# Layer norm inside its two neighbouring products, first weights fetched one stage early, and four heads run as one pipeline

**Profiler page.** The page is one execution under the profiler, slowest core; times in us unless marked ns, Lnnn a source line. Parts: engine busy times, 40 slices in busy tenths (PEclk is TensorE's granted clock), DMA queues, the critical chain, the costliest instruction groups (busy, mean ns, idle before and its releaser), DMA issues. The chain is left out here.

```text
span 5435.9 us, 43521 instructions
## 1 busy us (share of the span) xinstructions
PE 4848.3 (89%) x16224; PEld 2483.1 (46%) x16224; DVE 2699.4 (50%) x3760; ACT 1042.0 (19%) x1548; POOL 356.0 (7%) x242
## 2 busy tenths in 40 slices
PE   8988787899999898888977869988999988999996
PEld 3434443344444343343643324435888843444442
DVE  6545643735555431223534342554344355756767
ACT  1003331100001002343221110223334321110101
POOL 0014401000000000001220000000000010000000
PEclk9999998999999898888989989997999989999998
DMA  2221202211111222112122022444121021111112
GB/s 98 80 100 35 82 35 97 78 39 47 47 39 62 81 84 60 43 34 81 55 94 102 16 81 100 158 146 106 36 52 48 20 101 63 41 45 47 43 43 77
DMA packets 191861, 366.19 MB, mean 67 GB/s; under 512 B 102975, under 2 KB 104527, under 8 KB 190888
## 3 DMA queue, kind: packets, MB, share of 16 engines
q1 hardware_dynamic: 175576, 319.39, 17.5%
q0 software_dynamic: 8016, 29.36, 1.5%
q10 hardware_dynamic: 8064, 14.68, 0.7%
HBM read 264.65 MB, written 98.73 MB: 67 GB/s over the span
## 5 line engine op out<-in xcount | busy, mean ns | idle before, releaser
L157 PE MATMUL mlp_bank<-mlp_u,mlp_s 128*128 128x512 f32 x864 | 380.6, 596 | 5.4 <-DVEq L241 5.4
L157 PE MATMUL p_bank<-p_t,p_s 128*128 128x512 f32 x720 | 315.9, 595 | 3.6 <-DVEq L681 3.6
L157 PE MATMUL mlp_bank<-mlp_u,mlp_w 128*128 128x512 f32 x648 | 289.8, 597 | 15.3 <-DVEq L558 15.3
L157 PE MATMUL mlp_bank<-mlp_x,mlp_s 128*128 128x512 f32 x608 | 273.3, 592 | 0.0
L157 PEld LDWEIGHTS mlp_bank<-mlp_u,mlp_s 128*128 128x128 f32 x864 | 165.5, 192 | 215.8 <-issue 212.9
L2962 PE MATMUL rwin_half<-in_h,rwin_w 128*128 128x512 f32 x512 | 230.4, 609 | 21.7 <-DMA rwin_w<-in_w_in 10.9
L221 ACT ACTIVATE mlp_p<-mlp_bank 128x512 f32<-128x512 f32 x70 | 41.4, 591 | 953.3 <-PE mlp_bank L157 929.2
L157 PEld LDWEIGHTS p_bank<-p_t,p_s 128*128 128x128 f32 x720 | 137.1, 191 | 178.1 <-issue 176.3
L157 PEld LDWEIGHTS mlp_bank<-mlp_u,mlp_w 128*128 128x128 f32 x648 | 123.4, 191 | 172.4 <-issue 153.7
L231 DVE TENSOR_TENSOR mlp_sum_u<-mlp_bank,mlp_p 128x512 f32<-128x512 f32 x70 | 48.4, 692 | 307.3 <-PE mlp_bank L157 306.1
L1959 PE MATMUL stick_tile<-stream_x,stick_fw 128*128 128x512 f32 x384 | 187.3, 634 | 13.8 <-DMA stick_fw<-in_w_in 13.0
(11 more groups left out here) (684 smaller groups left out, 8640.8 us busy)
## 6 DMA issues: line engine op xcount, KB each, us to landing
mlp_w<-in_w_up SPq DMA_DIRECT2D x76, 512.0 KB, 4.2
proj<-p_ev SPq DMA_DIRECT2D x38, 512.0 KB, 2.6
p_w<-in_w_in SPq DMA_DIRECT2D x36, 512.0 KB, 5.9
mlp_w<-in_w_down SPq DMA_DIRECT2D x32, 512.0 KB, 4.6
first_w<-in_w_in SPq DMA_DIRECT2D x24, 512.0 KB, 5.9
p_w<-in_w_out SPq DMA_DIRECT2D x24, 512.0 KB, 5.9
hgnx_merge_g<-proj SPq DMA_DIRECT2D x8, 1536.0 KB, 7.5
mlp_w<-in_w_down SPq DMA_DIRECT2D x24, 384.0 KB, 3.6
```

The costliest lines, as they stand in the source:

```text
L157: mm = nc.tensor.matmul(self.bank[product - 1][:, :], lhs[:, p, :], rhs(name, p), start=p == 0, stop=p == kp - 1)
```

**Old kernel.**

| | before |
|---|---|
| median of 3 runs | 5443.0 us (5442.29 to 5450.13) |
| profiled execution, time / span | 5437.8 us / 5435.9 us |
| TensorE busy | 4848.3 us (89%), 16224 matmuls |
| VectorE busy | 2699.4 us (50%) |
| ScalarE busy | 1042.0 us (19%) |
| GpSimd busy | 356.0 us (7%) |
| mean granted TensorE clock | 0.944 of full |
| HBM traffic | 67 GB/s over the span |

**Computes.**

```python
def layer_norm(x, g, b):                      # end of block 2, eps = 1e-5
    mu = jnp.mean(xf, axis=-1, keepdims=True)
    var = jnp.mean(jnp.square(xf - mu), axis=-1, keepdims=True)
    return (xf - mu) * lax.rsqrt(var + NORM_EPS_2) * g + b
# block 2 ends:    x = layer_norm(ALPHA * x + merged @ w_out_2)
# block 3 begins:  h = rmsnorm(x, norm_mix_w);  p = h @ w_in_3   (and x is kept for the residual)

def stick_breaking_attention(q, k, v):        # 4 heads of 64, blocks of 128
        z = jnp.einsum('bhtd,bhsd->bhts', qb, kb) * scale
        causal = s_idx < t_idx
        log_beta = jax.nn.log_sigmoid(z)
        log_one_minus = jnp.where(causal, jax.nn.log_sigmoid(-z), 0.0)
        tail = lax.cumsum(log_one_minus, axis=3, reverse=True) - log_one_minus
        weights = masked_exp(causal, log_beta + tail)
        outs.append(jnp.einsum('bhts,bhsd->bhtd', weights, vb))
```

**Patch.**

- A class `Ahead` owns a stage's first weight buffer and semaphore outside the stage, and the stage ahead issues the transfer. It is used for the stages mlp1, stick, lin, p22, p31, rwin, p32 and mlp3.
- The residual sum and the layer norm's statistics move into p22 (`LayerRoot`). Applying it, and the RMS norm after it, move into p31 (`LayerInput`): p31 multiplies the activations before they have the RMS factor and scales its results by it, and a second copy of the activations with the factor is made for the stage rwin.
- p12 takes its even activation tiles ahead of its second weights and its odd tiles, and VectorE no longer waits for all eight tiles before it sums weights.
- In `stick_breaking` the four heads are one loop of 48 steps with look-ahead across heads, with a V buffer for each head.

```diff
+class Ahead:
+    def __init__(self, r, name, tiles, W=None):
+        n = len(tiles)
+        self.W = r.sb(name, [P, n, KD * P]) if W is None else W
+        self.w_in, self.tiles = r.sem(name + "_in"), tiles
+    def fetch(self, sp):
+        for i, src in enumerate(self.tiles):
+            sp.dma_start(self.W[:, i, :], src).then_inc(self.w_in, 16)
...
+        if n == 0 and self.ahead is not None:
+            return
...
+class LayerRoot:
+    def __init__(self, r, f, M, X, alpha, rstd, ones, eps):
+        self.f, self.M, self.X, self.alpha, self.rstd, self.ones, self.eps = f, M, X, alpha, rstd, ones, eps
+        self.acc, self.sq = r.sb("lacc", [P, T]), [r.sb(f"lsq{s}", [P, T]) for s in range(2)]
+        names = ("tiles_ready", "added", "mean_done", "centred", "squared", "sq_used", "var_ready", "root_ready", "root_own")
+        (self.tiles_ready, self.added, self.mean_done, self.centred, self.squared, self.sq_used, self.var_ready, self.root_ready,
+         self.root_own) = (r.sem(n) for n in names)
+    def add(self, nc, pool):
+        for pair in range(KD // 2 - 1):
+            pool.wait_ge(self.tiles_ready, pair + 1)
+            for e in range(1 if pair == 0 else 0, 2):
+                first = self.M[:, 0, :] if pair == 0 else self.acc[:, :]
+                if pair:
+                    pool.wait_ge(self.added, 2 * pair - 1 + e)
+                nc.gpsimd.tensor_tensor(self.acc[:, :], first, self.M[:, 2 * pair + e, :], ALU.add).then_inc(self.added, 1)
+    def total(self, nc, pe, jobs):
+        pe.wait_ge(self.f.copied, jobs)
+        pe.wait_ge(self.f.banks_free, 4 * (jobs - 1) + 1)
+        pe.wait_ge(self.added, KD - 3)
+        for h, cs in enumerate((LEFT, RIGHT)):
+            nc.tensor.matmul(self.f.bank[h][:, :], self.ones[:, :], self.acc[:, cs], start=True, stop=False)
+        pe.wait_ge(self.tiles_ready, KD // 2)
+        for h, cs in enumerate((LEFT, RIGHT)):
+            nc.tensor.matmul(self.f.bank[h][:, :], self.ones[:, :], self.M[:, KD - 2, cs], start=False, stop=False)
+            nc.tensor.matmul(self.f.bank[h][:, :], self.ones[:, :], self.M[:, KD - 1, cs], start=False, stop=True)\
+              .then_inc(self.mean_done, 1)
+        for k in range(KD):
+            pe.wait_ge(self.squared, k + 1)
+            for h, cs in enumerate((LEFT, RIGHT)):
+                mm = nc.tensor.matmul(self.f.bank[2 + h][:, :], self.ones[:, :], self.sq[k % 2][:, cs], start=k == 0,
+                                      stop=k == KD - 1)
+            mm.then_inc(self.sq_used, 1)
+    def squares(self, nc, act):
+        for k in range(KD):
+            act.wait_ge(self.centred, 2 * k + 2)
+            if k >= 2:
+                act.wait_ge(self.sq_used, k - 1)
+            nc.scalar.activation(self.sq[k % 2][:, :], self.M[:, k, :], ACT.Square).then_inc(self.squared, 1)
+        nc.scalar.preload_act_table_set("natural_log_exp_and_others")
+        act.wait_ge(self.var_ready, 2)
+        inverse_root(nc, Chain(act, self.root_own), self.rstd, self.acc[:, :], self.root_ready)
+    def blend(self, nc, ch, k, cs):
+        ch.step(nc.vector.scalar_tensor_tensor(self.M[:, k, cs], self.X[:, k, cs], self.alpha, self.M[:, k, cs],
+                                               ALU.mult, ALU.add))
+    def root(self, nc, dve, ch):
+        dve.wait_ge(self.mean_done, 2)
+        for k in range(KD):
+            for h, cs in enumerate((LEFT, RIGHT)):
+                nc.vector.scalar_tensor_tensor(self.M[:, k, cs], self.f.bank[h][:, :], -1.0 / D, self.M[:, k, cs],
+                                               ALU.mult, ALU.add).then_inc(self.centred, 1)
+        dve.wait_ge(self.centred, 2 * KD)
+        dve.wait_ge(self.sq_used, KD)
+        for h, cs in enumerate((LEFT, RIGHT)):
+            nc.vector.tensor_scalar(self.acc[:, cs], self.f.bank[2 + h][:, :], 1.0 / D, self.eps, ALU.mult, ALU.add)\
+              .then_inc(self.var_ready, 1)
+        dve.wait_ge(self.root_ready, 1)
+        newton(nc, ch, self.rstd[:, :], self.acc[:, :], self.sq[0][:, :])
...
+class LayerInput:
+    def __init__(self, r, f, M, H, H2, rstd, gain, beta, w, ones, eps, kept, slots, acc):
+        self.f, self.M, self.H, self.H2, self.rstd, self.gain, self.beta, self.w, self.ones, self.eps, self.kept = (
+            f, M, H, H2, rstd, gain, beta, w, ones, eps, kept)
+        self.slots, self.acc = slots, acc
+        self.shift, self.bank = r.sb("shift", [P, KD]), r.ps("normsum", [P, HT])
+        names = ("scaled", "h_ready", "x_ready", "squared", "added", "summed", "var_ready", "root_ready", "root_own", "kept_out")
+        (self.scaled, self.h_ready, self.x_ready, self.squared, self.added, self.summed, self.var_ready, self.root_ready,
+         self.root_own, self.kept_out) = (r.sem("in_" + n) for n in names)
+        self.order = (*range(0, KD, 2), *range(1, KD, 2))
+    def scale(self, nc, dve, ch):
+        ch.step(nc.vector.tensor_tensor(self.shift[:, :], self.beta[:, :], self.w[:, :], ALU.mult))
+        for k in self.order:
+            nc.vector.scalar_tensor_tensor(self.M[:, k, :], self.M[:, k, :], self.gain[:, k:k + 1], self.rstd[:, :],
+                                           ALU.mult, ALU.mult).then_inc(self.scaled, 1)
+    def inputs_head(self, nc, act):
+        for n, k in enumerate(self.order):
+            act.wait_ge(self.scaled, n + 1)
+            nc.scalar.activation(self.H[:, k, :], self.M[:, k, :], ACT.Identity, scale=self.w[:, k:k + 1],
+                                 bias=self.shift[:, k:k + 1]).then_inc(self.h_ready, 1)
+        act.wait_ge(self.h_ready, KD)
+    def inputs_tail(self, nc, act):
+        for pair in range(KD // 2):
+            for e in range(2):
+                k = 2 * pair + e
+                nc.scalar.activation(self.M[:, k, :], self.M[:, k, :], ACT.Identity, bias=self.beta[:, k:k + 1])\
+                  .then_inc(self.x_ready, 1)
+            if pair:
+                act.wait_ge(self.added, 2 * pair - 1)
+            for e in range(2):
+                act.wait_ge(self.x_ready, 2 * pair + e + 1)
+                nc.scalar.activation(self.slots[e], self.M[:, 2 * pair + e, :], ACT.Square).then_inc(self.squared, 1)
+        act.wait_ge(self.var_ready, 2)
+        inverse_root(nc, Chain(act, self.root_own), self.rstd, self.acc, self.root_ready)
+    def store(self, sp):
+        for k in range(KD):
+            sp.wait_ge(self.x_ready, k + 1)
+            sp.dma_start(self.kept[k], self.M[:, k, :]).then_inc(self.kept_out, 16)
+    def add(self, nc, pool):
+        for pair in range(KD // 2 - 1):
+            pool.wait_ge(self.squared, 2 * pair + 2)
+            if pair == 0:
+                nc.gpsimd.tensor_tensor(self.acc, self.slots[0], self.slots[1], ALU.add).then_inc(self.added, 1)
+            else:
+                for e in range(2):
+                    pool.wait_ge(self.added, 2 * pair - 1 + e)
+                    nc.gpsimd.tensor_tensor(self.acc, self.acc, self.slots[e], ALU.add).then_inc(self.added, 1)
+    def half(self, nc, pe, h):
+        cs = (LEFT, RIGHT)[h]
+        if h == 0:
+            pe.wait_ge(self.added, KD - 3)
+            pe.wait_ge(self.squared, KD)
+        else:
+            pe.wait_ge(self.var_ready, 1)
+        for n, x in enumerate((self.acc, *self.slots)):
+            mm = nc.tensor.matmul(self.bank[:, :], self.ones[:, :], x[:, cs], start=n == 0, stop=n == 2)
+        mm.then_inc(self.summed, 1)
+    def root(self, nc, dve, ch):
+        for h, cs in enumerate((LEFT, RIGHT)):
+            dve.wait_ge(self.summed, h + 1)
+            nc.vector.tensor_scalar(self.acc[:, cs], self.bank[:, :], 1.0 / D, self.eps, ALU.mult, ALU.add)\
+              .then_inc(self.var_ready, 1)
+        dve.wait_ge(self.root_ready, 1)
+        newton(nc, ch, self.rstd[:, :], self.acc, self.slots[0])
+    def apply(self, nc, ch, to, cs):
+        ch.step(nc.vector.tensor_tensor(to, to, self.rstd[:, cs], ALU.mult))
+    def copy(self, nc, ch, tiles):
+        for k in tiles:
+            ch.step(nc.vector.tensor_tensor(self.H2[:, k, :], self.H[:, k, :], self.rstd[:, :], ALU.mult))
...
                 for n in range(pairs + 1):
+                    if n == 1 and feed is not None:
+                        for k in range(0, KD, 2):
+                            sp.wait_ge(act_in[k], 16)
                     if n < pairs:
                         f.fetch(sp, n, KD // 2, [w[2 * n], w[2 * n + 1]])
+                    if n == 1 and layer_in is not None:
+                        given.store(sp)
+                    if n == pairs - 1 and then is not None:
+                        then.fetch(sp)
...
-                    for k in range(KD):
+                    for k in (*range(0, KD, 2), *range(1, KD, 2)):
                         pool.dma_start(B[:, k, :], feed[k]).then_inc(act_in[k], 16)
...
+                    elif which in ("B11", "B21") and layer_in is not None:
+                        pe.wait_ge(given.h_ready, KD // 2 * (1 + (which == "B21")))
```

(187 more changed lines are left out.)

361 lines of the change are left out of this document (117 added, 244 removed).

**Estimate beforehand.** TensorE was taken to bound the kernel, so its idle time at the seams counts. Gains of 70 + 45 + 10 + 20 = 145 us gave 5443 - 145 = 5298 us, range 5262 to 5338 us.

**Outcome.** The edit saved 1.5% of the run time.

The changed kernel took 5361.8 us (median of 4 runs, 5356.6 to 5368.7), beside 5446.4 us (4 runs) for the kernel before: a ratio of 0.9851, 95% interval 0.9839 to 0.9862. The medians are 84.6 us apart, and the ratio stands for 81 us. The forecast was 5298 us and a range of 5262 to 5338 us. The direction came out, the size was 58% of the 145 us that were forecast, and the time lies above the range. The profiled execution took 5356.6 us, its span is 5354.4 us, and the mean granted clock rose from 0.944 to 0.952.

What follows compares the result with a forecast made beforehand.

Steps and rivals of the forecast that it cites:

- the seam: Between p22's last product and p31's first: 118 us, of which about 37 stay and 11 go to p31's ramp; gain 70 us.
- the merged heads: Stick-breaking stage, four heads as one loop: drains at three head boundaries go, gain 20 us.
- the early weights: First weights arriving early for p22, p32, mlp3, stick, lin and rwin: waits of 63 us, counted as a 45 us gain.
- the ramp of the second stage: Inside p31: B21 and block sums wait for VectorE and ScalarE, TensorE sums the variance there; 11 us more.
- so I count 45: Early weights: of 63 us of waits, other loads and short preparation of activations then end the wait, leaving 45 us.
- The activations of p12: In p12 TensorE waited 30.1 us for y; even tiles first and second weights later take about 10 us of it.
- Many lie inside a head and stay; the drains at three head boundaries go: In stick, of about 49 us of waits for VectorE's results, only those at head boundaries go: 20 us.
- VectorE's additional scaling in p31: In p31: about 5 us in each 24 us pair, fitting in VectorE's idle time.
- The way to the other side: p31's pieces hold TensorE, early transfers meet stores, clock falls; 3% lower costs about 160 us, 5458 us; slower by over 0.2%: 0.02.

**Why the prediction was right in direction and wrong in size.**

The main cause of the outcome is the seam between the last product of block 2 and the first of block 3. With the norms put back as stages of their own, and all else as changed, the kernel took 5424.6 us instead of 5361.8: 62.8 us of the 85 come from there. What kept the rest of the forecast away are two terms, the merged heads (20 us forecast, 7.5 us lost) and the early weights (45 us forecast, 21.4 measured). With some 7 us for the other order of activations in p12, read from the traces, the four parts come to 83.7 of the 84.6 us.

**The seam, forecast 70 us: the mechanism right, and the size near.** The forecast was that most of the 118 us between the last product of block 2 and the first of block 3 go, and that the ramp of the second stage grows. TensorE's gap between the two products fell from 118.0 to 38.6 us, where the sum had 37. From the last product of the one stage to the second pair of tiles of the other the traces differ by 66 us. The run with the norms apart says 62.8; in it the second stage's first weights still come early and shorten the wait ahead of that stage by 5.0 us (24.96 to 19.95). The ramp inside the second stage was forecast as 11 us longer and is 13.5 longer: from p31's first product to its second pair it took 26.5 us (3187.05 to 3213.57) and takes 40.0 (3099.89 to 3139.91).

**First weights fetched by the stage ahead, forecast 45 us: the mechanism right, the term too large by a factor of two.** The step that failed is "so I count 45": it took off 18 us from the 63 us of waits put down to weights, for the other loads and preparations that would then end them. What is left of these waits in the changed kernel is 38.9 us. With each first transfer issued by its own stage again, and nothing else changed, the kernel took 5383.2 us in place of 5361.8, so the early transfers are worth 21.4 us. Such a wait begins when TensorE runs dry, and most of it is the end of the stage ahead; the weights only came last. The clearest is the MLP of the third block. In the trace of the kernel before, all engines:

```profile
4559.38 1.29 DVE L324 TENSOR_SCALAR p_nacc<-p_bank 128x512 f32<-128x512 f32 x2 [5.98 <-PE p_bank L314]
4560.70 1.06 ACT L93 ACTIVATE tail_root<-p_nacc 128x1024 f32<-128x1024 f32 x1 [5.11 <-DVE p_nacc L324]
...
4565.40 1.23 DVE L101 SCALAR_TENSOR_TENSOR tail_root<-p_nsq,tail_root 128x1024 f32<-128x1024 f32 x1
4567.56 1.76 SPq L133 DMA_DIRECT2D mlp_w<-in_w_up  x4
4567.59 4.26 ACT L451 ACTIVATE tail_z<-tail_z,main_c_ffn_w 128x1024 f32<-128x1024 f32 x4 [4.74 <-PEq L40]
...
4572.44 9.73 PE L157 MATMUL mlp_bank<-tail_z,mlp_w 128*128 128x512 f32 x16 [13.10 <-DMA mlp_w<-in_w_up]
```

Of the 13.10 us some 8 are the root and the barrier, and of the last 4.9 ScalarE's four scalings take 4.26 beside the transfer. Without the weights TensorE would have waited until ScalarE's end at 4571.85, an estimate from these rows, and 0.6 us were to be had. In the changed kernel the wait is 12.8 us. At p22 and p32 together 8.6 of 18.0 us remain, at the stick-breaking stage 6.8 of 13.0, at rwin 5.6 of 10.9, at lin 5.1 of 8.1.

**The activations of p12, the last product of block 1, in another order, forecast 10 us: about 7.** TensorE's wait for the activations fell from 30.1 us to 23.2, about 7 us by the traces; no run puts this order back alone. Up to the second block's first product (p21) 2.6 us are lost again, where TensorE's wait grew from 20.5 to 23.4 us. The load of two small tiles that moved ahead of this product fits that, and no run isolates it.

**The heads as one loop, forecast 20 us: wrong, it cost 7.5 us.** With the loops over heads put back alone the kernel took 5354.3 us in place of 5361.8, and TensorE's waits in the loop differ by about as much, 49.1 us with separate heads and 56.7 with merged ones. The step that failed was "Many lie inside a head and stay; the drains at three head boundaries go". What a boundary cost did go, but the waits inside a head did not stay: they grew by more. A boundary of the kernel before has no drain; it has a start-up. Its timeline of TensorE shows the values products and the next head's scores one behind the other, then a wait for VectorE's first result, and a short one three steps later:

```profile
2200.00 3.60 PE L1959 MATMUL stick_tile<-stream_x,stick_fw 128*128 128x512 f32 x8
2203.53 3.65 PE L2016 MATMUL stick_o<-stick_w,stick_v 128*64 128x512 f32 x8
2207.11 0.49 PE L1985 MATMUL stick_z<-stick_q,stick_k 64*128 64x128 f32 x2
...
2213.80 0.79 PE L1985 MATMUL stick_z<-stick_q,stick_k 64*128 64x128 f32 x2 [3.28 <-DVE stick_lb L2116]
...
2233.79 0.49 PE L1985 MATMUL stick_z<-stick_q,stick_k 64*128 64x128 f32 x2 [1.04 <-DVE stick_lb L2116]
```

Four start-ups come to 21.4 us (3.28 or 5.34 and 1.0 each). The merged loop pays one, 6.4 us, and so 15.0 us of waits went.

The other waits are another thing. ScalarE takes the steps in groups of three, and its third weight of a group waits until TensorE has done the values product of three steps ago. That product stands in TensorE's queue behind 3.4 us of projection quarter; then come ScalarE's and VectorE's links, and TensorE waits for them. In the changed kernel:

```profile
2220.74 1.07 PE L2156 MATMUL stick_o<-stick_w,stick_v 128*64 128x512 f32 x2
2221.91 0.52 ACT L2221 ACTIVATE stick_w<-stick_lb 128x384 f32<-128x384 f32 x1 [4.44 <-PE stick_o L2156]
2222.45 1.28 ACT L2214 ACT_TABLE_LOAD   x1
2223.74 1.14 ACT L2214 ACTIVATE stick_L<-stick_e 128x512 f32<-128x512 f32 x3
2224.41 0.69 DVE L2257 SCALAR_TENSOR_TENSOR stick_sp<-stick_z,stick_L 128x512 f32<-128x512 f32 x1 [6.43 <-ACT stick_L L2214]
...
2225.75 0.50 PE L2125 MATMUL stick_z<-stick_q,stick_k 64*128 64x128 f32 x2 [3.94 <-DVE stick_lb L2259]
```

The 1.28 us of table load stands inside the chain, as ScalarE goes from exponentials to logarithms. The Trainium skill, "ScalarE activation tables: per-element evaluation and per-set limits", section "What a function is on this engine", puts two functions of different sets one load of 1283 ns apart; the trace agrees, 1.28 us.

The weight shown is the third of a head. In the kernel before the same weight waits 0.54 us, and for VectorE, since the values products of the head ahead were done before this head began; the score that waits 3.94 us here waits 1.04 there:

```profile
2229.95 0.52 ACT L2078 ACTIVATE stick_w<-stick_lb 128x384 f32<-128x384 f32 x1 [0.54 <-DVE stick_lb L2137]
```

Separate heads have a wait behind this product twice a head (3.46 and 3.44 us), eight in all, 27.7 us. Merged heads have it four times a head from the second head on (2.92, 3.94, 3.46 and 4.13), 14 in all, 50.3 us. So 15.0 us of waits went and 22.6 us came. A head's period went from 103.3 us on average (2111.6 to 2421.6 in three) to 106.0 (2200.7 to 2412.7 in two).

That the misplaced product is the cause is shown by exchanging it with the quarter, and nothing else. Merged heads then took 5293.5 us, and of the 50.3 us of these waits 6.2 are left. Separate heads took 5311.8 us: of their 27.7 us 3.5 are left, and the 21.4 us of start-ups stay. So the 20 us that were forecast for the boundaries are there, 18.3 by these two runs (12.3 us of waits, and 5.8 us in which TensorE is busy longer, at a granted clock of 0.93 with separate heads and 0.97 with merged ones); in the order of the changed kernel more came in their place.

**VectorE's additional scaling in p31, forecast to fit in its idle time: right.** From the second pair of tiles to the next stage's first tile the time fell from 169.0 to 163.7 us, just by what the wait at that stage's start lost (10.9 to 5.6).

**The way to the other side,** a clock that falls as the pauses go, did not come: the mean granted clock rose from 0.944 to 0.952. That the parts put into p31 hold TensorE among its first products did come, but for 13.5 us.

**What to carry to other kernels.**

Before a wait is counted as a gain, follow it back to its start and ask what would end it if the named releaser were early; here 63 us of waits for weights were worth 21.4. In a queue with filler between the links of a chain, issue the product that another engine waits for first and the filler behind it: here exchanging two calls made a stage with the same 928 matmuls 64.7 us shorter. And before a boundary is removed, ask which waits it kept away: merging the heads cost 7.5 us in the old order of calls and gave 18.3 in the new one.

**What the runs showed of the hardware that was not expected.**

**A stall costs twice.** In the stick-breaking stage with merged heads, from its first projection tile on, putting the values product ahead of the quarter took out 44.1 us of TensorE's waits (56.7 to 12.6), but the time to the next stage's first tile fell by 64.7 us (432.6 to 367.9). The rest is the clock. For the changed kernel and the one with the exchange, from 2073.2 us to the stage's end (length; busy time and instructions of TensorE, its weight loads, VectorE, ScalarE, GpSimd; granted clock; DMA share; GB/s):

```profile
2073.20:2500.80 427.60, 370.06 (x928) 162.42 (x928) 113.84 (x247) 144.98 (x241) 20.39 (x8) 0.90 0.13 41
```

```profile
2073.20:2437.00 363.80, 349.44 (x928) 146.92 (x928) 114.13 (x250) 144.55 (x241) 20.39 (x8) 0.97 0.16 49
```

The same 928 matmuls were busy 20.6 us less, at a granted clock of 0.97 instead of 0.90. After a stall of 2.9 us a quarter of eight matmuls took 4.90 us instead of 3.60.

**VectorE's sums take longer beside GpSimd's adds.** With the norm inside the product, GpSimd adds squares while VectorE forms the activation sums. The changed kernel, all engines:

```profile
3114.33 7.07 DVE L269 TENSOR_TENSOR p_t<-out_g,p_t 128x512 f32<-128x512 f32 x4
...
3114.91 5.11 POOL L466 TENSOR_TENSOR p_wl<-p_wl,p_ev 128x1024 f32<-128x1024 f32 x2 [2.11 <-ACT p_ev L449]
```

With the norms as stages of their own, and GpSimd idle there, VectorE's timeline has the same four sums as

```profile
3186.85 3.20 DVE L269 TENSOR_TENSOR p_t<-out_g,p_t 128x512 f32<-128x512 f32 x4
```

The four groups of sums took 3.2, 5.1, 7.1 and 7.1 us instead of 3.2 each, 9.7 us more. Two adds of GpSimd take 5.11 us here and 4.77 in p22, so nearly all of the delay falls on VectorE. The Trainium skill, "SBUF — State Buffer", section "SBUF: two separate sides", says that a VectorE operation with two SBUF inputs and a GpSimd operation that reads SBUF take turns on a pair of ports, each holding it for its whole instruction. The trace agrees in part: 3.9 us more on VectorE beside 5.11 us of GpSimd, but 3.20 and 5.11 us end to end would be 1.2 us more than the 7.07 that it took. No run moves the adds alone.

TensorE's products on these sums wait for them. From the first of the 24 matmuls to the product behind them it took 18.8 us (3109.11 to 3127.90) where the kernel before took 10.3 (3196.41 to 3206.70): 5.2 us of waits, and the rest slower matmuls, the last eight 6.45 us. That is 8.5 of the 13.5 us by which the ramp is longer; the products that sum the variance on TensorE are another 5.2. The granted clock over the ramp was 0.87, and 1.00 before.
